# Roots of three mixers taken earlier and on other engines, residual loads spread between weights, and a down projection that ends tile by tile

**Profiler page.** One profiled execution on the slowest core, in us unless ns is written; L12 is line 12 of the kernel. 1 busy time (PEld: TensorE's weight loads), 2 busy tenths in 40 slices (PEclk: granted clock), 3 DMA queues, 4 the chain that ended last, 5 costly groups with the idle time before them and its releaser, 6 DMA issues.

```text
span 3216.6 us, 40295 instructions
## 1 busy us (share of the span) xinstructions
PE 3014.0 (94%) x16776; PEld 2502.8 (78%) x16776; DVE 1784.6 (55%) x2607; ACT 1132.2 (35%) x1997; POOL 397.0 (12%) x332
## 2 busy tenths in 40 slices
PE   5999999999998999999899997999889999999996
PEld 3998877877877998877787785787667888887885
DVE  7124267767766133467767644999644443443344
ACT  2222366764422222567663322132422111112232
POOL 0042023421000060024421000000010000000000
PEclk7999999899999999999899998999789999999998
DMA  6111100000233111100000121111022111112112
GB/s 234 41 46 53 55 31 1 1 1 14 93 127 114 45 48 45 49 31 1 1 1 14 53 97 46 33 47 31 1 99 92 48 50 48 53 46 79 49 49 72
DMA packets 50854, 163.93 MB, mean 51 GB/s; under 512 B 8416, under 2 KB 12016, under 8 KB 48624
## 3 DMA queue, kind: packets, MB, share of 16 engines
q1 hardware_dynamic: 50672, 161.36, 14.9%
HBM read 144.56 MB, written 16.78 MB: 50 GB/s over the span
## 4 chain that ended last, share of the span: by engine, by line
PE 77%; DVE 10%; ACT 8%; issue 2%; DMA 2%; POOL 1%; SPq 0%; DVEq 0%; ACTq 0%; POOLq 0%
PE ps L368 72%; PE ps L383 6%; ACT e L386 3%; DVE at_nm L977 3%; ACT pt L386 1%; DVE acc_mod L395 1%; DMA wa<-ada 1%; DVE na_s L970 0%; ACT stk L386 0%; DVE pt L1067 0%; DVE stk L395 0%; ACT na_k L386 0%; DVE na_q L395 0%; DVE na_kl L395 0%; ACT na_s L386 0%
## 5 line engine op out<-in xcount | busy, mean ns | idle before, releaser
L386 ACT ACTIVATE w_hi<-w_raw 128x1024 fp32r<-128x1024 f32 (+3 forms) x155 | 150.7, 973 | 1012.3 <-PE ps L368 989.4
L389 DVE TENSOR_TENSOR w_lo<-w_raw,w_hi 128x1024 fp32r<-128x1024 f32 (+3 forms) x155 | 176.3, 1138 | 426.0 <-ACT w_hi L386 425.9
L368 PE MATMUL ps<-h_hi,w_hi 128*128 128x512 f32 x1040 | 328.2, 397 | 33.0 <-DVE h_lo L395 10.1
L368 PE MATMUL ps<-w_hi,h_hi 128*128 128x512 f32 (+3 forms) x1024 | 356.4, 348 | 2.5 <-ACT lat_sq L386 1.7
L386 ACT ACTIVATE e<-ps,at_nm 128x1024 f32<-128x1024 f32 x224 | 249.7, 1115 | 303.4 <-DVE at_nm L977 275.9
L368 PE MATMUL ps<-w_lo,h_hi 128*128 128x512 f32 (+3 forms) x1024 | 353.5, 345 | 0.0
L368 PE MATMUL ps<-w_hi,h_lo 128*128 128x512 f32 (+3 forms) x1024 | 353.4, 345 | 0.0
L977 DVE TENSOR_REDUCE at_nm<-ps 128x1 f32<-128x1024 f32 x224 | 268.4, 1217 | 110.1 <-PE ps L368 109.0
L368 PE MATMUL ps<-h_lo,w_hi 128*128 128x512 f32 x1040 | 322.7, 392 | 0.0
L368 PE MATMUL ps<-h_hi,w_lo 128*128 128x512 f32 x1040 | 322.2, 391 | 0.0
L368 PE MATMUL ps<-stk,stk 96*128 96x512 f32 x832 | 260.5, 433 | 24.6 <-ACT stk L386 14.2
(11 more groups left out here) (346 smaller groups left out, 5162.0 us busy)
## 6 DMA issues: line engine op xcount, KB each, us to landing
wa<-ada SPq DMA_DIRECT2D x16, 1536.0 KB, 7.1
w_raw<-w_up SPq DMA_DIRECT2D x44, 512.0 KB, 3.5
w_raw<-w_out SPq DMA_DIRECT2D x24, 512.0 KB, 4.5
x_all<-x SPq DMA_DIRECT2D x24, 512.0 KB, 2.9
wd<-w_down SPq DMA_DIRECT2D x44, 256.0 KB, 2.6
na_bias<-na_bias SPq DMA_DIRECT2D x12, 768.0 KB, 4.2
x<-xT SPq DMA_DIRECT2D x16, 512.0 KB, 7.6
w_raw<-w_g SPq DMA_DIRECT2D x16, 512.0 KB, 3.6
```

The costliest lines, as they stand in the source:

```text
L368: return pe.e.matmul(out, lhsT, rhs, start=start, stop=stop)
L386: return act.e.activation(out, in_, func, **kw)
L389: return dve.e.tensor_tensor(out, a, b, op)
```

**Starting point.**

| | us |
|---|---|
| median of three runs | 3222.26 |
| the profiled execution, whole | 3218.45 |
| its span, first to last instruction | 3216.6 |
| TensorE busy with matmuls | 3014.0 |
| VectorE busy | 1784.6 |
| ScalarE busy | 1132.2 |
| GpSimd busy | 397.0 |
| mean granted TensorE clock (1 is full speed) | 0.959 |

**Computes.**

```python
h = rmsnorm(x, attn_norm)
q, k, v, g, gk_low, s5_u, rg_x, rg_gate = split(h @ w_in)
y_gla = rmsnorm(gated_linear_attention(q, k, v, gk_low), gla_norm) * silu(g)   # 4 heads of 128, norm per head
y_s5  = rmsnorm(s5_mixer(s5_u, ...), s5_norm)                                   # 256 wide
y_rg  = rmsnorm(rglru_mixer(rg_x, rg_gate, ...), rg_norm)                       # 256 wide
x = x + concat([y_gla, y_s5, y_rg]) @ w_out
h = rmsnorm(x, mlp_norm)
up, gv = split(h @ w_up)                      # 2816 wide each
x = x + (gelu(causal_conv(up)) * gv) @ w_down
return rmsnorm(x, final_norm)
```

**Modification.**

- `RING` is 4 instead of 2. In `pe_down`, the last four items of a half are multiplied tile by tile: all four items for tile 0, then for tile 1, and so on, and each tile is released to VectorE when its part is done. The buffers take the room that they had reserved.
- The norm sums are split anew: gla00, gla01 and s5 come first and stand ahead of `pe_gla_out(1)`; gla10, gla11 and rg come last, in bank 0. Their roots are taken by ScalarE (Ln, then Exp) with one Newton step of three instructions on VectorE, and no longer by GpSimd. The step leaves the negative of the root, so the gains come from `neg2`, their negative. ScalarE's table for Ln and Exp is loaded ahead of the squares of heads 0 and 1.
- The added square of s5 stands ahead of VectorE's states of heads 2 and 3, that of rg where both stood.
- `sp_out2` issues weight tiles 2, 3 and 4 behind residual tiles 0, 1 and 2; residual tiles 3 to 7 follow tile 4.

```diff
-RING = 2
+RING = 4
...
-        MIX_NORMS = ("gla00", "gla01", "s5", "rg", "gla10", "gla11")
+        MIX_NORMS = ("gla00", "gla01", "s5", "gla10", "gla11", "rg")
...
-            bank_free[bank] = mix_small.by(stage)
-
-        def dve_mix_small(stage, bank, norms):
-            dve.wait_ge(*mix_pe.by("sum", stage))
-            at = mix_columns(norms[0])
-            ts(mix_ms[:, at.start:at.start + len(norms) * NT], ps[:, bank, 0:len(norms) * NT], EPS, ALU.add).then_inc(
-                *mix_small.done(stage))
-
-        def pool_mix_roots(stage, norms):
-            pool.wait_ge(*mix_small.by(stage))
-            at = mix_columns(norms[0])
-            of = mix_ms[:, at.start:at.start + len(norms) * NT]
-            pool.e.tensor_tensor(of, of, minus_half[:, 0:1].to_broadcast([P, of.shape[-1]]), ALU.pow).then_inc(
-                *mix_root.done(stage))
+            bank_free[bank] = mix_dve.by(stage, "n1")
+
+        def mix_part(of, norms):
+            at = mix_columns(norms[0])
+            return of[:, at.start:at.start + len(norms) * NT]
+
+        def act_mix_root(stage, bank, norms):
+            act.wait_ge(*mix_pe.by("sum", stage))
+            rsqrt(mix_part(mix_ms, norms), ps[:, bank, 0:len(norms) * NT], mix_act, stage).then_inc(*mix_act.done(stage))
+
+        def dve_mix_root(stage, bank, norms):
+            dve.wait_ge(*mix_act.by(stage))
+            newton(mix_part(mix_ms, norms), mix_part(mix_tmp, norms), ps[:, bank, 0:len(norms) * NT], mix_dve, stage).then_inc(
+                *mix_dve.done(stage))
...
+            pe_mix_sums("first", 4, (gla_squares(0, 0), gla_squares(0, 1), ("s5", ((xc[0][:, :], s5_dve.by("sq")),))))
             pe_gla_out(1)
-            pe_mix_sums(0, 4, (gla_squares(0, 0), gla_squares(0, 1), ("s5", ((xc[0][:, :], s5_dve.by("sq")),)),
-                               ("rg", ((ra[:, 0, :], rg_dve.by("sq")),))))
             for hh in range(2):
-                pe_mix_spread(0, f"gla0{hh}", SPREAD_BANK[f"gla0{hh}"], gla_dve.by(0, "normed", hh))
-            pe_mix_sums(1, 2, (gla_squares(1, 0), gla_squares(1, 1)))
-            pe_mix_spread(0, "s5", SPREAD_BANK["s5"], s5_dve.by("out", 1))
-            pe_mix_spread(0, "rg", SPREAD_BANK["rg"], rg_dve.by("out", 1))
+                pe_mix_spread("first", f"gla0{hh}", SPREAD_BANK[f"gla0{hh}"], gla_dve.by(0, "normed", hh))
+            pe_mix_sums("last", 0, (gla_squares(1, 0), gla_squares(1, 1), ("rg", ((ra[:, 0, :], rg_dve.by("sq")),))))
+            pe_mix_spread("first", "s5", SPREAD_BANK["s5"], s5_dve.by("out", 1))
+            pe_mix_spread("last", "rg", SPREAD_BANK["rg"], rg_dve.by("out", 1))
             for hh in range(2):
-                pe_mix_spread(1, f"gla1{hh}", SPREAD_BANK[f"gla1{hh}"], gla_dve.by(1, "normed", hh))
+                pe_mix_spread("last", f"gla1{hh}", SPREAD_BANK[f"gla1{hh}"], gla_dve.by(1, "normed", hh))
...
             act_rg_roots()
+            act.e.preload_act_table_set("natural_log_exp_and_others")
             act_gla_square(0, 0)
             act_gla_square(0, 1)
+            act_mix_root("first", 4, MIX_FIRST)
             act_rg_squares()
             act.wait_ge(*rg_dve.by("y", 1))
             act_tile(out2_tile(0))
             act_gla_square(1, 0)
             act_gla_square(1, 1)
-            act.e.preload_act_table_set("natural_log_exp_and_others")
+            act_mix_root("last", 0, MIX_LAST)
...
             dve_gla_masked(1)
+            dve_s5_added()
             dve_gla_states(1)
+            dve_mix_root("first", 4, MIX_FIRST)
             dve_rg_scan()
             dve_tile(out2_tile(0))
-            dve_added_squares()
-            dve_mix_small(0, 4, MIX_FIRST)
+            dve_rg_added()
             dve_gla_out(0)
-            dve_mix_small(1, 2, MIX_LAST)
+            dve_mix_root("last", 0, MIX_LAST)
             dve_s5_norm()
...
         def sp_out2():
             sp.wait_ge(*g_parted.by(2, 2))
-            sp_residual(2, lambda t: x_all[2, t], "res")
             for t in range(DT):
-                sp_tile(out2_tile(t + 2))
+                sp.e.dma_start(x[:, t, :], x_all[2, t]).then_inc(*x_in[t].done("res", 2))
+                if t < 3:
+                    sp_tile(out2_tile(t + 2))
+            for t in range(DT):
+                if t >= 3:
+                    sp_tile(out2_tile(t + 2))
                 sp.wait_ge(*added.by(2, t))
                 sp.e.dma_start(x_all[3, t], x[:, t, :]).then_inc(*x_out[t].done(3))
...
         def pe_down():
             for i, (o, k) in enumerate(DOWN):
-                pe.wait_ge(*down_dve.by("gg", i))
-                for m in range(PART):
-                    if k == 0:
-                        claim_wide(2 * m)
-                    mm3_wide(2 * m, [a[:, i % RING, m * P:(m + 1) * P] for a in wd3], [a[:, i % RING, :] for a in gg3], k == 0,
-                             k == FT - 1).then_inc(*down_pe.done(i, m))
-                    if k == FT - 1:
+                if k < FT - RING:
+                    pe.wait_ge(*down_dve.by("gg", i))
+                    for m in range(PART):
+                        pe_down_product(i, m)
+                elif k == FT - RING:
+                    for m in range(PART):
+                        for n in range(i, i + RING):
+                            pe.wait_ge(*down_dve.by("gg", n))
+                            pe_down_product(n, m)
                         free_wide(2 * m, down_dve.by("x", o * PART + m))
```

More of the change, by code:

```diff
@@ L202, in build @@
         s5_set, s5_pe, s5_act, s5_dve = steps("s5_set"), steps("s5_pe"), steps("s5_act"), steps("s5_dve")
-        mix_pe, mix_small, mix_root = steps("mix_pe"), steps("mix_small"), steps("mix_root")
+        mix_pe, mix_act, mix_dve = steps("mix_pe"), steps("mix_act"), steps("mix_dve")
         rg_pe, rg_act, rg_dve = steps("rg_pe"), steps("rg_act"), steps("rg_dve")
@@ L296, in build @@
         gla_sm = [sb(f"gla_sm{t}", H0 + 48 + 8 * t, [P, 2, S]) for t in range(2)]
-        mix_ms = sb("mix_ms", G0 + 31.625, [P, 6 * NT])
+        mix_ms, mix_tmp = (sb(n, G0 + kb, [P, 6 * NT]) for n, kb in (("mix_ms", 31.625), ("mix_tmp", 31.8125)))
         gla_mask, decay = sb("gla_mask", 207.25, [P, P]), sb("gla_decay", G0 + 31.5, [P, 2, N_CHUNK])
@@ L1899, in pe_mix_spread @@
             free_wide(bank, used)
-        MIX_FIRST, MIX_LAST = ("gla00", "gla01", "s5", "rg"), ("gla10", "gla11")
+        MIX_FIRST, MIX_LAST = ("gla00", "gla01", "s5"), ("gla10", "gla11", "rg")
         SPREAD_BANK = {"gla00": 4, "gla01": 6, "s5": 4, "rg": 6, "gla10": 2, "gla11": 4}
@@ L1999, in dve_gla_out @@
                 dve.wait_ge(*gla_act.by(t, "copy", hh))
-                stt(o, o, v2("gla_norm"), wide(SPREAD_BANK[name]), ALU.mult, ALU.mult).then_inc(*gla_dve.done(t, "normed", hh))
+                stt(o, o, v2("gla_norm", neg2), wide(SPREAD_BANK[name]), ALU.mult, ALU.mult).then_inc(*gla_dve.done(t, "normed", hh))
                 dve.wait_ge(*gla_dve.by(t, "normed", hh))
@@ L2097, in dve_rg_norm @@
             for t in range(2):
-                stt(yr[t][:, :], yr[t][:, :], v2("rg_norm")[:, t:t + 1], wide(SPREAD_BANK["rg"]), ALU.mult,
+                stt(yr[t][:, :], yr[t][:, :], v2("rg_norm", neg2)[:, t:t + 1], wide(SPREAD_BANK["rg"]), ALU.mult,
                     ALU.mult).then_inc(*rg_dve.done("out", t))
@@ L2346, in dve_s5_norm @@
             for t in range(2):
-                stt(ys[t][:, :], ys[t][:, :], v2("s5_norm")[:, t:t + 1], wide(SPREAD_BANK["s5"]), ALU.mult,
+                stt(ys[t][:, :], ys[t][:, :], v2("s5_norm", neg2)[:, t:t + 1], wide(SPREAD_BANK["s5"]), ALU.mult,
                     ALU.mult).then_inc(*s5_dve.done("out", t))
@@ L2404, in dve_added_squares, with dve_rg_added @@
             tt(xc[0][:, :], xc[0][:, :], xc[1][:, :], ALU.add).then_inc(*s5_dve.done("sq"))
+        def dve_rg_added():
             for k in range(2):
@@ L2407, in dve_added_squares @@
             tt(ra[:, 0, :], ra[:, 0, :], ra[:, 1, :], ALU.add).then_inc(*rg_dve.done("sq"))
-        def pool_mixers():
-            pool_mix_roots(0, MIX_FIRST)
-            pool_mix_roots(1, MIX_LAST)
         def act_mixers():
@@ L2613, in pe_down, with pe_down_product @@
             for i, (o, k) in enumerate(DOWN):
-                pe.wait_ge(*down_dve.by("gg", i))
-                for m in range(PART):
-                    if k == 0:
-                        claim_wide(2 * m)
-                    mm3_wide(2 * m, [a[:, i % RING, m * P:(m + 1) * P] for a in wd3], [a[:, i % RING, :] for a in gg3], k == 0,
-                             k == FT - 1).then_inc(*down_pe.done(i, m))
-                    if k == FT - 1:
-                        free_wide(2 * m, down_dve.by("x", o * PART + m))
+                if k < FT - RING:
[7 more added lines that the diff above has]
+                            pe_down_product(n, m)
+                        free_wide(2 * m, down_dve.by("x", o * PART + m))
+        def pe_down_product(i, m):
+            k = DOWN[i][1]
+            if k == 0:
```

(4 more changed lines are left out.)

4 lines of the change are left out of this document (2 added, 2 removed).

**Predicted.** TensorE, 77% of the chain of waits, was taken as the bound, with gains only where it idles or runs at its low clock: 13.9 + 7.4 - 1.4 + 1.8 = 21.7 us off 3222.26, said as 3200, range 3190 to 3209.

**Effect.** The edit saved 0.87% of the run time.

The changed kernel took 3193.49 us (median of four, 3188.93 to 3197.01), the one before 3220.64 over four runs. The ratio is 0.9913, with a 95% interval of 0.9899 to 0.9928: 23 to 33 us faster. Forecast was 3200, range 3190 to 3209. The profiled execution, 3197.01 us, is the longest of the four; its span is 3195.2 us, 21.4 less than before, and the sum of the prediction said 21.7.

The account below looks back on a forecast made before the run.

Parts of the forecast that it names:

- The mixers: From kv(1) to the norm of s5: sums moved ahead of gla_out(1) and new roots gain 13.9 us, range 10 to 17.
- The first spreads: Two spreads on TensorE right behind gla_out(1), claimed to take 5.0 us, to 2324.8.
- The last sums: Sums of gla10, gla11 and rg: about 7.2 us, 5.1 if the clock holds, 10.3 at the low clock.
- The spread of s5 up to its norm: End of the mixers: spread of 2.8 us at the low clock, norm starting 0.25 us later, at 2335.0.
- all slow: Upper bound for the end of the 48 sums behind kv(1): 2305.0, against 2302.1 taken and 2299.8 all fast.
- The loads: Second projection: residual loads no longer delay weight tile 2; 4.89 us idle and 2.5 us of slow stretch go, gain 7.4.
- The way down: Loss of 1.4 us between the halves, gain of 1.8 us before the last sum; four slots otherwise give nothing.
- up to 3: Way down, between the halves: the loss of 1.4 us grows to 3 if the clock falls in the idle time.
- The clock did not hold in gla_out(1): Rival, 10%: TensorE stays at 1.00 through gla_out(1), under 10 us; mixers gain 26, in all 33.8, 3188.5 us.
- The loads did not hold tile 2: Rival, 5%: residual loads hold weight tile 2 of the second projection as before; without the 7.4 us, 3208.
- the late scan kept its slack: Rival, 5%: root takes its upper bound, VectorE's late scan becomes the wait, reordered sums give nothing; 7.8 us left, 3214.5.
- the low clock did not outlive the mixers: Rival, 3%: low clock lasts into the second projection, tiles take 21.8 us instead of 10.9; two give 3222, three 3233.

Follow-up runs that it names:

- half: The changed kernel, but the first half of the way down keeps the item order and only the last half ends tile by tile; 3196.96 us, ratio 0.9923.
- ahead: As half, with ScalarE and VectorE preparing three items of the way down ahead instead of one; 3191.46 us, ratio 0.9913.
- mix_only: The kernel before with only the new order of the norm sums and the roots on ScalarE and VectorE; 3209.17 us, ratio 0.9963.
- item_order: As ahead, but item order in both halves of the way down, so no tile order at all; 3190.22 us, ratio 0.9912.
- sp_only: The kernel before with only the residual loads spread between the weight tiles; 3215.95 us, ratio 0.9982.
- warm_wide: The changed kernel with 6 unused products of 512 columns, one after every fourth of the 24 first sums; 3200.43 us, ratio 0.9942.
- down_only: The kernel before with only the rings of four and the last four items of each half tile by tile; 3221.15 us, ratio 1.0002.
- sums_behind: The changed kernel with the first sums back behind gla_out(1) and their root at matching later places on ScalarE and VectorE; 3209.22 us, ratio 0.9969.
- after_again: The changed kernel as it is, timed once more in five rounds against the kernel before; 3198.59 against 3220.08 us, ratio 0.9932.
- warm_small: The changed kernel with 12 unused products of 128 columns, one after every second of the 24 first sums; 3202.83 us, ratio 0.9944.

**Why the prediction was right.**

**The mixers**, forecast 13.9 us, were 14.1 in the profile that fell to the result, and 9.1 to 11.1 in the five others with the same mixers. Step by step: gla_out(1) started at kv(1)'s end + 7.8 us, forecast + 7.5; the clock fell 2.6 us into the sums, where I took 2.9 from the sums of the first layer. gla_out(1) 17.6 us as forecast. The first spreads 5.8 us, forecast 5.0. The last sums 5.3 us, since the clock held almost to their end; forecast 7.2 (7.4 by the rule that I used for the first 48). The spread of s5 up to its norm 3.6 us, forecast 3.0. The root took 1.1 us (forecast 1.4) and was hidden; both table load and added square cost nothing. So the mechanism is as forecast, but the agreement to 0.2 us is luck: three steps came out longer, by 1.7 us together, and one, the last sums, 1.9 shorter, and in half, ahead and mix_only those sums took 8.1 us. The range for this part, 10 to 17, was a little too high at its lower end: I had bounded the first sums by "all slow", 2305.0, and did not carry it into the range, and in item_order, where kv(1) and all 48 sums were slow, the gain was 9.1. The 2.9 us were a lucky choice as well: the kernel before shows the fall at the same distance from kv(1) with TensorE idle.

**The loads**, forecast 7.4: 7.7, and add to root is 90.4 in all eleven profiles with the edit. Between norm and add the changed kernel lost 0.7 us, a stretch of low clock behind VectorE's parts that was longer than before; I had no term for it.

**The way down**, forecast a loss of 1.4 between the halves and a gain of 1.8 at the end. The restart of item 23 came at F + 9.03 (F = 3043.10, when the first half's products end), forecast F + 8.87, so the order that I read from the code was right. The wait at the end was 3.94 us, forecast 3.9. What I put at its lower bound was the clock: it fell behind the 2.55 us of idle, 8 matmuls took 3.40 instead of 1.82 us, 1.6 us more, as in the "up to 3" of the text. That and the later weights of item 2 (0.6 us) make +1.8 instead of -0.4. Neither comes from the change: compared like with like, the way down gains 0.4 to 0.8 us, where the forecast has 0.4. And the reason that I gave for leaving the clock out, that 2.06 us of idle did not lower it, does not hold: sp_only shows a fall behind 2.07 us. The last sum got part of the high clock, 2.95 instead of 3.75 us, the gain that was named beside it.

**The rivals.** The clock did not hold in gla_out(1), in any of the executions without wide products. Behind busy one-column sums gla_out(1) ran its 17.6 us at 0.50, and behind 512-column products it ran 10.6 us, mostly at 1.00. The Trainium skill says in "TensorE: Matmul & The Clock Gate", section "The HAM clock gate (the "warmup" mystery)", that sustained matmul activity releases the throttle. The first number speaks against that for the sums and gla_out(1); the second agrees, and so do the spreads, in which the clock came back in every kernel with the changed mixers where it was low. The loads did not hold tile 2, the late scan kept its slack (VectorE waited 6.17 us for the spread), and the low clock did not outlive the mixers.

The median fell by 27 us in the first timing and by 21.5 in the second. From kv(1) to the end, the part that the change touches, the two profiles of the changed kernel are 20.1 and 18.5 us shorter than the one before, so 21.7 is 2 to 3 us too high for it; that the first profile's whole span fell by 21.4 holds 1.4 us from before kv(1), where nothing was changed. The forecast of 3200 and the 3193.49 measured differ by more than the terms do, and the untouched part, which varies by 10 us, is the likely reason; only one of the four runs behind that median has a profile. Why that part varies was not taken apart: it lies ahead of kv(1), much of it in the two attention layers (941.7 to 951.4 us between the latent sums of the first and of the second layer).

**What to carry over.**

Where an engine idles for a chain on another, fill the gap with work that comes behind it anyway; that was worth 8 to 13 us here, the new roots without it 1.1. Do not put bulk loads in one go ahead of the weights that the next step needs. And where a ring is read in tile order at a block's end, its slots come free late: prepare further ahead, or keep the item order wherever another block follows. To see a change of 0.3% in a kernel whose untouched part scatters by as much, compare stretches between fixed points, not only times.

**What the runs showed of the hardware.**

A busy TensorE is not one at its high clock: through the 17.6 us of gla_out(1) (products of 64 and 128 columns) it was busy without a pause, at 1.2 GHz, in every profile but warm_wide.

Where the clock fell at kv(1) did not depend on what came behind kv(1). In twelve of the fourteen profiles it fell from 2.4 to 1.2 GHz 5.8 to 6.0 us behind the start of kv(1), alike with TensorE idle from kv(1)'s end on (before, sp_only, down_only, sums_behind), with one-column sums there, and with small or wide products between them. In after_again and item_order it fell within kv(1), 1.7 and 0.4 us from its start. So these sums did not hold the clock, but nothing here shows that they lowered it; 2.6 us of idle stood ahead of kv(1) in all fourteen, and what set the moment was not found. A fall needs no idle time ahead of it: the last sums follow the spreads without a pause, at 1.00, and in the six profiles with the changed mixers the clock fell between 2.2 us into them (mix_only, half) and just behind their end (changed, item_order).

The same idle time can be followed by a fall or not. Between the halves of the way down, 2.54 or 2.55 us of it were followed by a fall in three executions (changed, warm_small, warm_wide) and by none in three others (after_again, down_only, sums_behind), and 2.06 or 2.07 us by a fall in one (sp_only) and by none in two (before, mix_only). So the same gap costs 0 or some 1.6 us more. What decides between the two was not found.
